# Half as many, twice as wide: the GpSimd subtracts that make the low part of each weight chunk

## The diff under test

GpSimd's loop over a chunk goes in steps of 1024 columns where it went in steps of 512. A chunk of 2048 columns is subtracted by two instructions in place of four, one of 1024 by one in place of two; the one chunk of 128 columns keeps its single instruction. The same elements are read and written, and `lo_ready` is still raised once per chunk.

```diff
                 pool.wait_ge(hi_ready, c + 1)
                 if c >= RING:
                     pool.wait_ge(*chunk_used[c - RING])
-                for a in range(0, size, 512):
-                    n = min(512, size - a)
+                for a in range(0, size, 1024):
+                    n = min(1024, size - a)
                     ins = nc.gpsimd.tensor_tensor(w_lo[c % RING][:, a:a + n], w_raw[c % RAW][:, a:a + n],
                                                   w_hi[c % RING][:, a:a + n].bitcast(F32), ALU.subtract)
                 ins.then_inc(lo_ready, 1)
```

## What the kernel has to compute

```python
def _swiglu(x, w1, w2):
    gate, up = jnp.split(x @ w1, 2, axis=-1)
    return (jax.nn.silu(gate) * up) @ w2

for l in range(DEPTH):                       # DEPTH = 2
    if l % 2 == 0:
        h = _even_mixer(x, even_w_in[j], even_w_out[j], ...)   # x @ w_in, recurrence + attention, @ w_out
    else:
        h = _odd_mixer(x, fox_w_in[j], fox_w_out[j], ...)      # x @ w_in, attention, @ w_out
    x = _layer_norm(ALPHA * x + h, ln1_g[l], ln1_b[l])
    x = _layer_norm(ALPHA * x + _swiglu(x, ffn_w1[l], ffn_w2[l]), ln2_g[l], ln2_b[l])
```

## Where the time went without the edit

| | before |
|---|---|
| time, median of 3 runs | 1504.71 us (1501.55 to 1505.2) |
| profiled execution: its own time, its span | 1505.2 us, 1503.4 us |
| TensorE matmuls busy | 1413.9 us (94%) |
| VectorE busy | 480.4 us (32%) |
| ScalarE busy | 499.9 us (33%) |
| GpSimd busy | 528.4 us (35%), 421 instructions |
| chain of waits, share of the span | PE 82%, DVE 8%, ACT 6%, POOL 1% |
| mean granted clock of TensorE | 0.962 of full speed |

### Its profile

One profiled execution on the slowest core, in us unless ns is written; L12 is line 12 of the kernel. 1 busy time (PEld: TensorE's weight loads), 2 busy tenths in 40 slices (PEclk: granted clock), 3 DMA queues, 4 the chain that ended last, 5 costly groups with the idle time before them and its releaser, 6 DMA issues.

```text
span 1503.4 us, 19247 instructions
## 1 busy us (share of the span) xinstructions
PE 1413.9 (94%) x7260; PEld 1184.6 (79%) x7260; DVE 480.4 (32%) x1120; ACT 499.9 (33%) x824; POOL 528.4 (35%) x421
## 2 busy tenths in 40 slices
PE   7999996799999999999899998889899999999997
PEld 6888874588888888877878887867779888888776
DVE  3356526553111111014537261633361111110105
ACT  4313236423223232112435554544323323232110
POOL 5421412034444445341342322202234444445350
PEclk9999998899999999999999999979799999999998
DMA  6311121022333333221232121021023333233211
GB/s 217 112 38 48 57 85 56 1 84 61 108 101 96 92 91 112 98 85 29 85 113 57 57 57 57 1 84 56 29 70 91 92 95 102 87 96 113 97 56 56
DMA packets 136323, 117.45 MB, mean 78 GB/s; under 512 B 5412, under 2 KB 112036, under 8 KB 136232
## 3 DMA queue, kind: packets, MB, share of 16 engines
q1 hardware_dynamic: 136232, 116.23, 24.7%
HBM read 114.12 MB, written 2.10 MB: 77 GB/s over the span
## 4 chain that ended last, share of the span: by engine, by line
PE 82%; DVE 8%; ACT 6%; issue 3%; POOL 1%; DMA 0%; ACTq 0%; DVEq 0%; POOLq 0%; SPq 0%
PE banks L448 24%; PE banks L450 24%; PE banks L449 24%; PE banks L870 2%; PE banks L888 2%; PE banks L734 1%; ACT w_hi L985 1%; PE banks L879 1%; POOL w_lo L945 1%; ACT p_fox L1207 1%; PE banks L519 1%; DVE xT_lo L1259 1%; PE banks L834 1%; DVE small L1554 1%; PE banks L801 1%
## 5 line engine op out<-in xcount | busy, mean ns | idle before, releaser
L945 POOL TENSOR_TENSOR w_lo<-w_raw,w_hi 128x512 fp32r<-128x512 f32 x417 | 528.2, 1299 | 936.6 <-ACT w_hi L985 936.6
L448 PE MATMUL banks<-xT_lo,w_hi 128*128 128x512 f32 (+2 forms) x928 | 347.0, 374 | 2.5 <-DVEq L1261 2.4
L449 PE MATMUL banks<-xT_hi,w_lo 128*128 128x512 f32 (+2 forms) x928 | 344.7, 371 | 0.0
L450 PE MATMUL banks<-xT_hi,w_hi 128*128 128x512 f32 (+2 forms) x928 | 344.6, 371 | 0.0
L985 ACT ACTIVATE w_hi<-w_raw 128x2048 fp32r<-128x2048 f32 (+1 forms) x107 | 200.0, 1869 | 213.1 <-PE banks L450 177.7
L448 PE MATMUL banks<-w_lo,xT_hi 128*128 128x512 f32 (+1 forms) x608 | 222.6, 366 | 10.6 <-ACT o_fox L1007 3.9
L450 PE MATMUL banks<-w_hi,xT_hi 128*128 128x512 f32 (+1 forms) x608 | 215.0, 354 | 0.0
L449 PE MATMUL banks<-w_hi,xT_lo 128*128 128x512 f32 (+1 forms) x608 | 215.0, 354 | 0.0
L448 PEld LDWEIGHTS banks<-xT_lo,w_hi 128*128 128x128 f32 (+1 forms) x928 | 175.6, 189 | 32.5 <-issue 3.3
L450 PEld LDWEIGHTS banks<-xT_hi,w_hi 128*128 128x128 f32 (+1 forms) x928 | 175.4, 189 | 30.1
L449 PEld LDWEIGHTS banks<-xT_hi,w_lo 128*128 128x128 f32 (+1 forms) x928 | 175.6, 189 | 29.2
(11 more groups left out here) (167 smaller groups left out, 1285.5 us busy)
## 6 DMA issues: line engine op xcount, KB each, us to landing
w_raw<-in_ffn_w_dram SPq DMA_DIRECT2D x92, 512.0 KB, 4.0
w_raw<-in_ffn_w_dram SPq DMA_DIRECT2D x20, 1024.0 KB, 4.9
w_raw<-in_fox_w_in_dram SPq DMA_DIRECT2D x16, 1024.0 KB, 5.8
w_raw<-in_even_w_in_dram SPq DMA_DIRECT2D x14, 1024.0 KB, 5.0
w_raw<-in_even_w_out_dram SPq DMA_DIRECT2D x4, 1024.0 KB, 5.1
w_raw<-in_fox_w_out_dram SPq DMA_DIRECT2D x4, 1024.0 KB, 6.4
x_res<-in_x_dram SPq DMA_DIRECT2D x4, 512.0 KB, 8.1
out_dram<-x_res SPq DMA_DIRECT2D x4, 512.0 KB, 2.6
```

The source lines that it names most:

```text
L448: mm(acc, l_hi, r_lo, start=first, stop=False)
L449: mm(acc, l_lo, r_hi, start=False, stop=False)
L450: return mm(acc, l_hi, r_hi, start=False, stop=final)
L945: ins = nc.gpsimd.tensor_tensor(w_lo[c % RING][:, a:a + n], w_raw[c % RAW][:, a:a + n], w_hi[c % RING][:, a:a + n].bitcast(F32), ALU.subtract)
```

## A guess before measuring

The prediction took TensorE, with three matmuls per product, to bound the kernel where the change acts. Three waits shortened by 0.25 us, 0.75 us in all (0.05%), gave 1503.9 us, 8 times in 10 between 1501.0 and 1506.5 us.

## Timing with the edit

New time over old: 1.0052, so slower.

The changed kernel takes 1511.19 us (1509.88 to 1512.2, 6 runs), the kernel before 1502.51 us beside it: a ratio of 1.0052, with a 95% interval from 1.0042 to 1.0063. It is slower by about 8 us, and the prediction had said 1503.9 us, within 0.3% of before.

What follows compares the result with a forecast made beforehand.

Steps and rivals of the forecast that it cites:

- GpSimd sits idle until the next chunk: In the dense stages, four subtracts take 5.04 us per chunk, then GpSimd has nothing to do before the next chunk.
- nearly all of its 528 us is off the path that sets the end: Whole kernel: almost none of GpSimd's 528 us was said to set the end time, which TensorE's matmuls bound.
- TensorE feels only the chunks that it waits for: Only three waits for GpSimd, 4.1 us together, were to pass the saving of 0.25 us each on to TensorE.
- The cost of a subtract: GpSimd's subtracts: 0.18 us fixed plus 2.19 ns per element, so about 2.42 us for one 1024 wide.
- A chunk was to save 0.25 us: Per 2048-wide chunk on GpSimd: two new subtracts take about 4.8 us where four took 5.04 us.
- GpSimd's busy time was to fall by some 25 us: Over all chunks, the 0.25 us saved per chunk adds up to some 25 us of GpSimd's time.
- the gain of 0.75 us in three places: Ahead of the last down products of either layer and at the second mixer's start: 0.25 us each, 0.05% of the time.
- The way to end slower that was named: Shifted pauses lower TensorE's clock in three more stretches at 0.84, 1.6 us per 10 us: 1509.5 us; chance of slower 0.05.

## Looking back

### Why the prediction was wrong

**The main cause, which the prediction did not have.** Some VectorE instructions and GpSimd's subtracts exclude each other, for whole instructions. A VectorE instruction of two SBUF operands, or a `tensor_scalar` or small copy from SBUF to SBUF, waits until the running subtract ends, and a wide one lasts 2.40 us where a narrow one lasted 1.30. VectorE's busy time, with the same 1120 instructions, is 469.3, 480.4 and 493.7 us with subtracts of 256, 512 and 1024 columns, and the time relative to 512 is 0.9979, 1 and 1.0052. The waits become fewer and longer, and what a long one costs depends on where it falls. In the second mixer (the attention of the odd layer) the five short instructions that make a root took 45.3 us in all before and 47.7 after. But the wait moved to the first of them, line 1515 (253 to 522 ns on average), behind which ScalarE takes the root, and TensorE waits for ScalarE: four of its pauses became 1.1 us longer each, as much as a subtract did. At the normalisation TensorE waits for VectorE itself (5.6 us before, 7.7 after). The four kinds of waits that grew add 9.1 us; others shrank, so TensorE stood idle 7.2 us longer, of the 8.3 us by which the profiled executions part. Not all of the 9.1 us is a first-hand wait: 2.48 us follow a load of weights that had itself been issued later.

With the short instructions taken out of the second mixer, at both widths, the wide subtracts no longer made TensorE idle there: 24.1 us with 512 and 21.8 with 1024, where the change had taken it from 31.2 to 38.0. The loss fell from 8.7 to 4.6 us by the medians.

The Trainium skill has this rule (SBUF — State Buffer, section Who interferes with whom): a VectorE instruction with two SBUF inputs contends with a GpSimd instruction that reads SBUF, one in a 2-port mode contends with GpSimd too, and whoever comes first holds the shared ports for the whole instruction. The traces agree: after the change 36 of 37 instructions of two SBUF operands or of `tensor_scalar` from SBUF that began under a subtract were stretched, to an end 0.017 to 0.030 us behind that of a subtract in the root's short ones, and none of 94 `tensor_tensor` with an operand in PSUM was. Whether a `tensor_scalar` here ran in a 2-port mode no run shows.

**The step that failed** is the one from "GpSimd sits idle until the next chunk" to "nearly all of its 528 us is off the path that sets the end", with the sum built on it, that TensorE feels only the chunks that it waits for: three times 0.25 us gained, and no term for an engine that the subtracts hold up. It looked at who waits for GpSimd's result, 4.1 us in all, and not at who can't run while GpSimd does. TensorE's wait for GpSimd did shrink, by 0.3 us, while its idle time as a whole grew by 7.2. No semaphore stands between a subtract and VectorE's instructions, so the list of waits doesn't name it. It could be read in the profile before all the same: line 1271, on 4 elements per partition, took 385 ns on average and line 1273 on as many 195 ns, where one undisturbed takes 0.16 us; and line 1469 with its bias in SBUF took 1544 ns on average, though three of the four took 1.28 us.

**What held.** The cost of a subtract was forecast as 0.18 us and 2.19 ns per element, 2.42 us for 1024; it took 2.40. A chunk was to save 0.25 us and saved 0.30; GpSimd's busy time was to fall by some 25 us and fell by 32. Of the gain of 0.75 us in three places, the part in the two SwiGLUs is there too: with the wide subtracts only in them, where VectorE has no such instruction beside them, TensorE stood idle 0.6 us less, and the time was the same (0.9998, from 0.9986 to 1.0009).

**The way to end slower that was named** came out near the measured time, 1509.5 us, by luck: it had TensorE's clock fall at more places. The clock did fall at a new place in the second mixer, but was higher at others: the mean granted clock is 0.963 in 15 runs of the changed kernel and 0.963 in 19 of the one before, and TensorE's busy time grew by 1.1 us only. With all subtracts 256 columns wide, where a chunk takes longer (5.6 us), the kernel was not slower but faster.

### What to carry to other kernels

An engine off the critical path can still hold another one up with no semaphore between them: before making GpSimd's instructions longer, see what VectorE does beside them, and look for small VectorE instructions whose mean is a multiple of their shortest. Where VectorE has chains of small SBUF to SBUF instructions on the path, cut GpSimd's work into short instructions there (here 256 columns, 0.7 us), even at more busy time of GpSimd; where VectorE reads PSUM or is idle, the width hardly matters (0.9998 of the time with only the SwiGLU's subtracts wide). An operand in PSUM took a `tensor_tensor` out of the contention in all 94 cases here.

### What the runs showed of the hardware

The exclusion hands over instruction by instruction: a short waiting instruction of VectorE slips in between two subtracts that stand back to back, ends within 0.03 us of the first one's end, and the next one waits for the whole second subtract. A start 0.03 us too late costs the whole of it: in the changed kernel line 1469 began at 339.49 us, a subtract at 339.46, and it took 3.38 us in place of 1.28:

```profile
339.46 5.64 POOL L945 TENSOR_TENSOR w_lo<-w_raw,w_hi 128x1024 fp32r<-128x1024 f32 x2 [17.24 <-ACT w_hi L985]
```

```profile
339.49 3.38 DVE L1469 SCALAR_TENSOR_TENSOR x_res<-x_res,stats,rows_even 128x1024 f32<-128x1024 f32 x1
```

It holds the other way too: the two subtracts took 5.64 us there, 0.9 us more than elsewhere, and the second ended only at 345.10 us, since it had to wait for VectorE until 342.87.

A lower clock can follow a pause, though the runs' mean doesn't move: in the second mixer TensorE paused 2.05 us for the softmax in the changed kernel (0.98 before), and from 949 to 958 us it was granted 0.62 of full speed on average, which is the lower level of 1.2 GHz for most of that time (1.00 before, from 942 to 958 us). With subtracts of 256 columns the same pause took 1.13 us, and the clock from 942 to 949 us was 0.76; so the pause need not be much longer, and what decides is left open. The row after the change:

```profile
949.00:958.00 9.00, 8.35 (x41) 7.44 (x42) 5.63 (x21) 2.90 (x9) 1.74 (x1) 0.62 0.00 0
```
